# A hybrid retention and attention layer: another order of the weight work ahead of the first pair of row tiles

## What was changed

On VectorE T3's pieces are interleaved with the low halves of V2 and K2, T2 is made ahead of the weights of the own keys, and the copy of the first turned query tile (`keep_turned(2)`) moves from behind T4's low half to behind the first scaling. On ScalarE the high halves of T1/T3 are interleaved with V2/K2, and the gains of the second tile and T2's high half go ahead of own keys (`keep_rk`). The constants and sinks are loaded behind the last piece of K2/V2. Two waits on T4 are added where its data is overwritten.

```diff
--- before.py
+++ after.py
@@ -558,9 +558,9 @@
             load_kv1(3)
             load_vk2(1)
             load_vk2(2)
+            load_vk2(3)
             sp.dma_start(cst[:, C_CAUSAL:], consts[:, C_CAUSAL:]).then_inc(const_in, 16)
             sp.dma_start(sink[:, :], sinks.partition_broadcast(P)).then_inc(const_in, 16)
-            load_vk2(3)
             load_rows(2)
             load_a1(0)
             load_b1(0)
@@ -1014,6 +1014,7 @@
             def keep_rv(t):
                 act.wait_ge(unit_done, unit(RV, t))
                 act.wait_ge(t2_lo, 1)
+                act.wait_ge(t4_made, 1)
                 nc.scalar.copy(v_own[:, t, :], own_bank(RV, t)[:, :]).then_inc(rv_read, 1)
 
             def gain_b(s, half):
@@ -1142,22 +1143,23 @@
             keep_turned_aq(1)
             keep_gate(2)
             keep_gate(3)
-            for j in range(HALF_KT):
-                vk2_high(j)
-                if j == 1:
-                    t13_high(0)
+            vk2_high(0)
+            vk2_high(1)
+            t13_high(0)
+            vk2_high(2)
+            t13_high(1)
             keep_rq(0)
+            vk2_high(3)
             keep_rq(1)
-            t13_high(1)
+            t13_high(2)
             x_square(2)
-            t13_high(2)
             t13_high(3)
-            keep_rk(0)
-            x_square(3)
-            keep_rk(1)
             gain_b(0, 0)
             gain_b(0, 1)
             t2_high()
+            x_square(3)
+            keep_rk(0)
+            keep_rk(1)
             keep_akav(2)
             x_square(4)
             left_high("P1", 0)
@@ -1402,6 +1404,8 @@
             def keep_turned(n):
                 kind, t = TURNS[n]
                 dve.wait_ge(turned, n + 1)
+                if kind == "rq":
+                    dve.wait_ge(t4_made, 1)
                 if kind == "ak":
                     last = nc.vector.tensor_copy(ak_t[:, :], ps_turn[:, 0:3 * P])
                 else:
@@ -1551,27 +1555,30 @@
             for j in range(HALF_KT):
                 kv1_low(j)
                 t1_make(j)
-            for j in range(HALF_KT):
-                t3_make(j)
+            t3_make(0)
+            t3_make(1)
             vk2_low(0)
             vk2_low(1)
+            t3_make(2)
             t13_low(0)
             vk2_low(2)
             vk2_low(3)
+            t3_make(3)
+            t13_low(1)
+            for j in range(HALF_KT):
+                t2_make(j)
             own_weights(0)
             own_weights(1)
-            t13_low(1)
             row_var(2)
             t13_low(2)
             t13_low(3)
-            for j in range(HALF_KT):
-                t2_make(j)
+            t2_low()
             row_var(3)
-            t2_low()
             pair_scales(0)
             make_s1(0)
             t4_make()
             scale_a(0, 0)
+            keep_turned(2)
             left_low("P1", 0)
             left_low("P5", 0)
             make_s3(0)
@@ -1579,14 +1586,13 @@
             scale_a(0, 1)
             left_low("P6", 0)
             t4_low()
-            keep_turned(2)
             row_var(4)
             left_low("P2", 0)
             make_s4(0)
+            keep_turned(3)
             row_var(5)
+            left_low("P7", 0)
             pair_scales(1)
-            keep_turned(3)
-            left_low("P7", 0)
             for s in range(PAIRS):
                 nxt, late_pair, u = s + 1 < PAIRS, s == PAIRS - 1, att_of(s)
```

## What the kernel has to compute

```python
h = rms_norm(x, g_pre)                       # x: (1, 2048, 1024)
proj = einsum('bsd,dc->bsc', h, w_in)        # 3328 columns
rq, rk, rv, rg, aq, ak, av, ag = split(proj)
ret = retention(rq, rk, rv) * silu(rg)       # 4 heads of 128, chunks of 128, state carried over the sequence
att = swa_sink_attention(aq, ak, av, sinks) * silu(ag)   # window 128, 8 query heads, 2 kv heads
out = concat([ret, att]) @ w_out
return x + rms_norm(out, g_post)
```

## Baseline

| | |
|---|---|
| median of 3 runs | 301.87 us (300.82 to 301.94) |
| profiled execution | 300.95 us, span of its slowest core 299.2 us |
| spans of the 8 cores | 296.1 to 299.2 us |
| granted TensorE clock, mean | 0.979 to 0.984 |
| TensorE busy | 281.5 us (94%) |
| VectorE busy | 194.0 us (65%) |
| ScalarE busy | 158.3 us (53%) |

### One profiled run, no edit

How to read it: one execution, slowest core, us unless ns; L and a number is a source line. 1 busy time by engine, 2 the same in 40 slices (tenths; PEclk the granted TensorE clock), 3 DMA queues, 4 the chain that set the end, 5 groups by cost and what they waited for, 6 DMA issues and landing times.

```text
span 299.2 us, 4937 instructions; the slowest of 8 cores (296.1 to 299.2 us)
## 1 busy us (share of the span) xinstructions
PE 281.5 (94%) x1401; PEld 235.5 (79%) x1401; DVE 194.0 (65%) x414; ACT 158.3 (53%) x350; POOL 17.8 (6%) x25
## 2 busy tenths in 40 slices
PE   8999999999385999999999999999999999999992
PEld 7888888888264878888888888888798888789881
DVE  2768468779289466657667856946956773827543
ACT  4767696872934365567376447528507544233030
POOL 0000100006002001001001000100100000001100
PEclk9999999999958899999999999999999999999998
DMA  7999999931223043323323321222113004643403
GB/s 159 302 323 336 320 317 311 290 139 51 71 73 105 15 161 107 104 74 105 107 70 104 88 60 49 106 90 70 39 35 113 29 13 158 187 136 84 128 1 140
DMA packets 15065, 38.69 MB, mean 129 GB/s; under 512 B 1856, under 2 KB 1984, under 8 KB 15040
## 3 DMA queue, kind: packets, MB, share of 16 engines
q1 hardware_dynamic: 14896, 38.39, 40.6%
q10 hardware_dynamic: 144, 0.00, 0.0%
HBM read 37.34 MB, written 1.05 MB: 128 GB/s over the span
## 4 chain that ended last, share of the span: by engine, by line
PE 69%; DMA 13%; ACT 6%; issue 5%; DVE 3%; SPq 2%; DVEq 0%; ACTq 0%; POOLq 0%
PE proj L738 46%; PE proj L836 7%; DMA biased<-w_blocks 5%; DMA late<-w_lates 5%; PE ps_state L681 4%; DMA stage<-first 3%; PE proj L779 3%; PE proj L632 2%; PE ps_pair L753 1%; SPq L463 1%; ACT w_sb L958 1%; PE ps_turn L675 1%; DVE w_sb L1241 1%; ACT w_sb L1115 1%; ACT stage L926 1%
## 5 line engine op out<-in xcount | busy, mean ns | idle before, releaser
L738 PE MATMUL proj<-w_sb,x_sb 128*128 128x512 f32 x588 | 141.2, 396 | 0.3 <-ACT tok L1074 0.3
L738 PEld LDWEIGHTS proj<-w_sb,x_sb 128*128 128x128 f32 x588 | 109.7, 190 | 23.2 <-issue 0.8
L632 PE MATMUL proj<-w_sb,x_sb 128*128 128x512 f32 x240 | 57.3, 400 | 0.0
L632 PEld LDWEIGHTS proj<-w_sb,x_sb 128*128 128x128 f32 x240 | 46.1, 194 | 9.7
L1050 ACT CAST x_sb<-stage 128x512 fp32r<-128x512 f32 x35 | 21.1, 623 | 45.7 <-DVE stage L1343 45.7
L1373 DVE TENSOR_TENSOR x_sb<-stage,x_sb 128x512 fp32r<-128x512 f32 x35 | 23.6, 686 | 21.3 <-ACT x_sb L1050 21.3
L604 POOL TENSOR_TENSOR rs<-zs,minus_half 128x1 f32<-128x1 f32 x16 | 14.4, 910 | 197.4 <-DVE zs L1303 197.4
L1343 DVE SCALAR_TENSOR_TENSOR stage<-stage,gain,proj 128x128 f32<-128x128 f32 x48 | 13.4, 342 | 12.3 <-PE proj L703 12.3
L1024 ACT ACTIVATE stage<-stage,gain 128x128 f32<-128x128 f32 x56 | 17.8, 396 | 1.8 <-DMA stage<-x_turned 1.8
L926 ACT ACTIVATE stage<-stage 128x1024 f32<-128x1024 f32 x16 | 17.1, 1068 | 0.3 <-DMA stage<-x_rows 0.2
L1373 DVE TENSOR_TENSOR x_sb<-s_sb,x_sb 128x512 fp32r<-128x512 f32 x14 | 9.7, 692 | 7.5 <-ACT x_sb L1050 6.6
(11 more groups left out here) (164 smaller groups left out, 357.8 us busy)
## 6 DMA issues: line engine op xcount, KB each, us to landing
stage<-x_rows SPq DMA_DIRECT2D x18, 512.0 KB, 3.8
stage<-x_turned SPq DMA_DIRECT2D x28, 256.0 KB, 2.9
late<-first SPq DMA_DIRECT2D x8, 256.0 KB, 5.8
stage<-w_blocks SPq DMA_DIRECT2D x4, 512.0 KB, 10.2
late<-w_lates SPq DMA_DIRECT2D x4, 512.0 KB, 11.1
stage<-w_out_att SPq DMA_DIRECT2D x4, 512.0 KB, 4.1
stage<-w_out_ret SPq DMA_DIRECT2D x4, 512.0 KB, 3.5
stage<-first SPq DMA_DIRECT2D x6, 256.0 KB, 8.5
```

Of the source, the lines that this page charges most:

```text
L632: mm = nc.tensor.matmul(own_bank(b, t)[:, :], x_part(t, xp, k), w_part(b, wp, k), start=(k == 0 and xp + wp == 0), stop=(k == KT - 1 and x ...
L738: mm = nc.tensor.matmul(bank[:, :], left(g, xp)[:, k, :], w_sb[:, RIGHT_SLOT[p], wp, k, :], start=(p in ("P1", "P5", "P2") and k == 0 and ...
```

## Forecast, written ahead of the run

TensorE was taken to bound the kernel: waits of 6.4 and 3.0 us plus slow clock of 1.7 and 1.2 us make 12.3, less 2.5 for a new wait is 9.8. Forecast 292.0 us, between 289.5 and 296.0.

## Measured

The kernel now needs 4.0% less time.

| | before | after |
|---|---|---|
| median | 301.84 us (300.82 to 301.94) | 289.36 us (289.23 to 290.65) |
| ratio, 95% interval | | 0.9603 [0.9569, 0.9638] |
| profiled execution | 300.95 us | 289.29 us |
| spans of the 8 cores | 296.1 to 299.2 us | 286.8 to 287.5 us |
| granted clock, mean | 0.979 to 0.984 | 0.994 to 0.998 |

What follows compares the result with a forecast made beforehand.

Steps and rivals of the forecast that it cites:

- The bound: Whole kernel: TensorE is busy in nine tenths of nearly every slice; the change acts in its hole from 77 to 97 us.
- two holes: TensorE, 77 to 97 us: waits of 6.4 us for the first ratio's diagonal and 3.0 us for the first turned copy.
- The second hole: TensorE's 3.0 us wait for the first turned query tile's copy, behind two 2.3 us passes over T4; it would go.
- The times worked out from pass durations: After the change: T2's low half done at 73 us, diagonal 75 to 76, first turned copy about 80, second 88.5.
- one way to lose: Constants arriving after 80 us would hold own weights and VectorE's low halves: about 304 us; chance of slower 0.03.
- The slow clock: TensorE after each hole: 24 products and 12 products run slower, 1.7 and 1.2 us more; both stretches would go.
- The new wait: TensorE waits for the second turned copy, behind T4's low half, P2 and s4: about 2 us, perhaps half a microsecond slow clock.
- 12.3 less 2.5: Sum for TensorE's hole: 12.3 us of waits and slow clock won, 2.5 us lost to a new wait, net 9.8 us.

## Review

### Why the prediction was right, and what it sized too small

**Main cause.** The kernel went from 301.84 to 289.36 us mainly because the high half of the weight combination T2 (ScalarE's cast, `t2_high`) no longer stands behind own keys (`keep_rk`) and gains (`gain_b`) in ScalarE's queue, and T2's four sums, which it reads, are made earlier on VectorE. On core 2 the sums are done at 68.1 instead of 74.1 us and the high half starts at 68.2 instead of 78.4; VectorE's low half and the diagonal of the ratio follow, and TensorE's wait for that diagonal, 3.5 to 6.4 us by core, and the slow clock behind it are gone. With only ScalarE's own keys and one row's squares put back in front, the wait returned with 4.3 to 4.5 us on every core and the time rose by 5.2 us; with the whole old order of the weights on both engines it rose by 6.0 us (by the ratios to the kernel before on the same chip). So ScalarE's new order is needed. That VectorE's is needed too is read from the trace and was not run by itself: before the change own keys on ScalarE waited for T2's sums on all eight cores, and the high half could not start before the sums were done, at 74.1 us on core 2, so ScalarE's order by itself could win at most 4.3 of the 10.2 us there (an estimate from these rows). Part of the sums' 6.0 us is the order of the loads: with only the constants moved they were done at 71.1 us on core 2. The Trainium skill ("TensorE: Matmul & The Clock Gate", Architectural detail: the array is 16× 32×32, not 1× 128×128) says that the queues of ScalarE and VectorE are strictly first in, first out; the trace agrees, since before the change ScalarE sat idle for 5.4 us in front of own keys, with the gains, whose load had been issued at 49.8 us, standing behind them.

**The bound: TensorE, with two holes (waits) made by VectorE's and ScalarE's order.** Right. Both waits lay on the path: on core 2 the start of the first pair's products moved 12.4 us and the span 12.2 us, so almost nothing was given back later.

**The second hole (the first turned copy behind T4's low half).** Right, and a cause of its own: with the copies of the turned tiles alone put back to their old places the kernel was 3.7 us slower, TensorE waiting 3.6 to 4.2 us for the first copy. With the new order of the weights alone, without the early copies and late constants, only 7.9 us were won, of the 12.0 us that the change wins by its ratio.

**The times worked out from pass durations.** On core 2 they held within about 1 us: T2's low half done at 73 us (measured 72.97), the diagonal at 75 to 76 (done at 74.8), the first turned copy at about 80 (78.8 to 79.5), the second at 88.5 (done at 87.9). The forecast saw one way to lose: constants that arrive too late for own weights, the scale factors of own keys. They did not: own weights ran at 68 us without a pause.

**The slow clock, put at 2.9 us.** Too small; this is a step that missed. The forecast counted 1.7 us on the 24 matmuls of own values and 1.2 us on the 12 of the first product, by the pieces of the chain of waits. By the starts of work on core 2 the slow stretches cost 4.1 us: 0.7 on the spreading and transposes behind the first wait, 2.0 on the 24 products, 0.3 on the transposes behind the second, 1.15 on the first product. The 2.0 us count only because both waits went: when a later wait remains, it takes such time up (shown in the last section). In the stretch from 84 to 93 us core 2 had a granted clock of 0.73 before, a mix of the levels of 1.2 and 2.4 GHz, and 1.00 after. The Trainium skill ("TensorE: Matmul & The Clock Gate", What's actually happening) says that the low level is the default and activity releases it; the trace agrees so far that every low stretch looked at here follows a wait of TensorE.

**The new wait, put at 2.5 us with its slow clock.** Too large; this is the other size that missed. The wait for the second turned copy came where forecast, but as 1.4 us, and the product behind it took 3.0 us, the full-clock duration. The first product was forecast to end at 86.4 us and ended at 86.7 on core 2, at 86.4 to 87.2 by core.

Together: 9.5 us of waits and 4.1 of slow clock gone, 1.4 of new wait, 12.2 us on core 2, against 12.3 less 2.5 forecast. The two errors, 1.2 and 1.1 us, go the same way and add up: 292.0 us was forecast, and the measured 289.36 us lies just under the low end of the range, 289.5 us. (0.9603 of 301.87 us would be 289.9, just inside.)

**What was not counted: the order of the loads.** The prediction treated the late constants only as a risk and gave them no term in the gain. In the kernel before they were one: with only these loads moved behind the last piece of K2/V2 it was faster, ratio 0.9912 [0.9890, 0.9935], 2.7 us. Before the change ScalarE took the last piece of K2/V2 at 61.5 us on core 2 after 2.05 us of waiting, and at about 59.5 us on core 1 without any; their spans were 299.2 and 296.3 us. In that execution the slowest core was the one whose piece came last. Within the changed kernel, putting the constants back in front cost 0.9 us, less than can be told from nothing. The gains of the parts overlap and do not add up to a unique split. That the sum left this term out and was still of the right size is partly luck: it was taken from core 2, whose 6.4 us of wait contained the lateness.

### What to carry to other kernels

When TensorE waits, go back through the chain until an engine sits idle with ready work queued behind a blocked instruction; that place in the queue, not the pass that TensorE names, is what to move. Ask also what blocks the instruction: here own keys waited for sums that another engine made late. Add to the price of each wait the slow clock on everything behind it, taken from the starts of the same work on one core in both kernels, short transposes too, but only up to the next wait that stays. Where the cores of one program differ by some microseconds, compare when the same late load arrives on each: a load that half of them need may stand behind one that none needs yet.

### What the runs showed of the hardware

The same wait was not always followed by the same clock. With the change kept but the constants loaded ahead of the last piece of K2/V2 again, core 0 waited 2.3 us and its next 12 products took 3.02 us, while core 5 waited 2.1 us and the same products took 4.59 us; with own keys put back in front on ScalarE a wait of 1.9 us was followed by 4.49 us. With the copies of the turned tiles put back, cores 1 and 7 both waited 3.64 us, and the 12 products behind took 4.58 us on core 1 and 3.00 us on core 7; their spans were 291.5 and 289.1 us. So in these runs a wait cost up to about 2 us more than its own length, or nothing more, and a forecast for the slowest of eight cores should count the dearer case.

The slow stretch costs nothing when a wait that ends on another engine's time stands behind it. With only the constants moved in the kernel before, cores 2 and 3 both waited 3.4 us for the diagonal, and the 24 products behind took 5.73 us on core 2 and 7.69 us on core 3. But core 2 then waited 5.5 us for the first turned copy and core 3 2.9 us, and their spans were 296.5 and 296.4 us. TensorE's timeline there, core 2:

```profile
81.82 5.73 PE L632 MATMUL proj<-w_sb,x_sb 128*128 128x512 f32 x24
93.03 1.09 PE L675 MATMUL ps_turn<-cst,tok 128*128 128x128 f32 x4 [5.48 <-DVE late L1409]
```

and core 3:

```profile
82.18 7.69 PE L632 MATMUL proj<-w_sb,x_sb 128*128 128x512 f32 x24
92.74 0.64 PE L675 MATMUL ps_turn<-cst,tok 128*128 128x128 f32 x4 [2.86 <-DVE late L1409]
```

The first pair of cores of this section, with the constants ahead of the last piece: rows of TensorE's timeline, core 0:

```profile
88.64 0.63 PE L675 MATMUL ps_turn<-cst,kv_sb 128*128 128x128 f32 x4 [2.31 <-DVE late L1413]
89.03 3.02 PE L738 MATMUL proj<-w_sb,x_sb 128*128 128x512 f32 x12
```

and core 5 of the same execution:

```profile
88.90 0.63 PE L675 MATMUL ps_turn<-cst,kv_sb 128*128 128x128 f32 x4 [2.13 <-DVE late L1413]
89.29 4.59 PE L738 MATMUL proj<-w_sb,x_sb 128*128 128x512 f32 x12
```

Loads queued in one order on all cores did not arrive at one time: in the same execution ScalarE's first cast of a K1/V1 piece waited 1.27 us for its load on core 4 and 3.74 us on core 6, and the spans of these cores were 286.2 and 290.5 us.
